# Two low-rank products: by halves of the tokens, or one whole product after the other

**Profile.** One profiled execution on the slowest core, in us unless ns is written; L12 is line 12 of the kernel. 1 busy time (PEld: TensorE's weight loads), 2 busy tenths in 40 slices (PEclk: granted clock), 3 DMA queues, 4 the chain that ended last, 5 costly groups with the idle time before them and its releaser, 6 DMA issues.

```text
span 1949.0 us, 52600 instructions
## 1 busy us (share of the span) xinstructions
PE 1795.5 (92%) x23219; PEld 1450.0 (74%) x23219; DVE 681.0 (35%) x1814; ACT 503.3 (26%) x1207; POOL 100.4 (5%) x155
## 2 busy tenths in 40 slices
PE   5999999988988899999998899999999989999993
PEld 3776777777766578899987764587777778999982
DVE  4340125666664332111012500405887241111105
ACT  2112213333332122111112200314887131111103
POOL 2111100000000002000001000000000001000002
PEclk9999999999999996999999999898999998999997
DMA  8565745333334487899988983444000387999934
GB/s 301 158 239 187 265 130 165 101 101 104 116 115 128 149 255 298 328 409 415 418 326 232 271 153 112 134 120 120 2 2 2 73 339 262 412 414 416 418 141 157
DMA packets 195382, 413.48 MB, mean 212 GB/s; under 512 B 53686, under 2 KB 135314, under 8 KB 186674
## 3 DMA queue, kind: packets, MB, share of 16 engines
q1 hardware_dynamic: 176386, 357.95, 53.5%
q0 software_dynamic: 11040, 39.85, 5.7%
q10 hardware_dynamic: 7760, 12.79, 1.8%
HBM read 356.84 MB, written 57.91 MB: 213 GB/s over the span
## 4 chain that ended last, share of the span: by engine, by line
PE 45%; issue 7%; DVE 5%; DMA 2%; ACT 1%; DVEq 1%; POOL 0%; ACTq 0%; SPq 0%
PE bank L2001 12%; PE bank L1996 6%; PE bank L2014 5%; PE bank L2020 4%; PE bank L1723 3%; PE bank L2869 3%; PE bank L1978 2%; PE bank L2979 1%; PE bank L1989 1%; PE bank L3014 1%; DMA rows<-y_slots,pos 1%; PE bank L2926 1%; DVE region_a L3280 1%; PE bank L2801 1%; PE bank L2101 1%
## 5 line engine op out<-in xcount | busy, mean ns | idle before, releaser
L1996 PE MATMUL bank<-wg,slot_x 128*32 128x384 f32 x1056 | 122.3, 501 | 3.7 <-ACT slot_x L2188 2.4
L1996 PE MATMUL bank<-wu,slot_x 128*32 128x384 f32 x1056 | 120.7, 492 | 4.2 <-issue 4.2
L2001 PE MATMUL bank<-wg,slot_x 128*32 128x128 f32 x1056 | 123.7, 279 | 0.0
L2001 PE MATMUL bank<-wu,slot_x 128*32 128x128 f32 x1056 | 120.9, 275 | 0.0
L2014 PE MATMUL bank<-wd,actT 128*32 128x384 f32 x1056 | 117.5, 486 | 1.3 <-ACT actT L2211 1.3
L2001 PEld LDWEIGHTS bank<-wu,slot_x 128*32 128x32 f32 x1056 | 116.2, 111 | 2.7
L2020 PE MATMUL bank<-wd,actT 128*32 128x256 f32 (+1 forms) x704 | 118.1, 326 | 0.0
L2001 PEld LDWEIGHTS bank<-wg,slot_x 128*32 128x32 f32 x1056 | 116.3, 113 | 1.0
L640 PE MATMUL bank<-xm,wp 128*128 128x272 f32 x480 | 113.3, 395 | 0.0
L640 PEld LDWEIGHTS bank<-xm,wp 128*128 128x128 f32 x480 | 90.2, 190 | 20.7 <-issue 2.7
L2416 DVE TENSOR_TENSOR act<-bank,act 128x384 f32<-128x384 f32 x32 | 17.8, 558 | 250.5 <-PE bank L2001 250.5
(11 more groups left out here) (643 smaller groups left out, 4014.0 us busy)
## 6 DMA issues: line engine op xcount, KB each, us to landing
wg<-in_moe_w_gate_dram SPq DMA_DIRECT2D x22, 2048.0 KB, 11.8
wu<-in_moe_w_up_dram SPq DMA_DIRECT2D x22, 2048.0 KB, 16.4
wd<-in_moe_w_down_dram SPq DMA_DIRECT2D x22, 2048.0 KB, 11.8
xT<-in_ada_w_dram SPq DMA_DIRECT2D x40, 1024.0 KB, 5.8
w<-in_moe_w_gate_dram SPq DMA_DIRECT2D x10, 2048.0 KB, 11.8
fT<-in_moe_w_up_dram SPq DMA_DIRECT2D x10, 2048.0 KB, 16.4
gall<-in_moe_w_down_dram SPq DMA_DIRECT2D x10, 2048.0 KB, 11.5
wp<-in_rwkv_w_rkv_dram SPq DMA_DIRECT2D x24, 512.0 KB, 4.6
```

What stands on the lines that cost most here:

```text
L1996: mm = pe.matmul(ps[32 * j:32 * j + 32, 0:GW], x[:, k, 32 * j:32 * j + 32], w[:, k, 0:GW], start=k == 0, stop=k == KT - 1)
L2001: mm = pe.matmul(ps[96:128, q * 128:(q + 1) * 128], x[:, kk, 32 * q:32 * q + 32], w[:, kk, GW:FF], start=kk == 0, stop=kk == KT - 1)
```

**Old kernel.**

- median of 3 runs: 1950.79 us
- lowest to highest: 1941.21 to 1951.43 us
- profiled execution: 1950.79 us
- its span: 1949.0 us
- TensorE (PE) busy: 1795.5 us, 92% of the span
- PE weight loads (PEld): 1450.0 us, 74%
- VectorE (DVE) busy: 681.0 us, 35%
- ScalarE (ACT) busy: 503.3 us, 26%
- mean granted TensorE clock: 0.965 of full speed

**Computes.**

```python
w = -jax.nn.softplus(-(P['rwkv_w0'][l] + jnp.tanh(xm[3] @ P['rwkv_w1'][l]) @ P['rwkv_w2'][l])) - 0.5
a = jax.nn.sigmoid(P['rwkv_a0'][l] + (xm[4] @ P['rwkv_a1'][l]) @ P['rwkv_a2'][l])
g = jax.nn.sigmoid(xm[5] @ P['rwkv_g1'][l]) @ P['rwkv_g2'][l]
kk = heads(k * P['rwkv_k_k'][l]).astype(jnp.float32)
kk = kk * lax.rsqrt(jnp.maximum(jnp.sum(kk * kk, axis=-1, keepdims=True), 1e-24))
k = k * (1 + (a - 1) * P['rwkv_k_a'][l])
decay = jnp.exp(-jnp.exp(heads(w).astype(jnp.float32)))
y, s = wkv7_scan(heads(r), decay, heads(k), heads(v), -kk, kk * a_h, s0)
```

**Modification.** Step 0 of prep computes the w2 product for both halves of the tokens (banks 5 and 6), takes one Tanh over both banks, then computes the a2 product for both halves in the same banks, and takes one Tanh of that. On PE, w2 stands after `pe_post` and a2 in `pe_second`, after `pe_sample`; before, the two came ahead of and behind `pe_post`. On ACT the step stands after `act_post`; before, it stood ahead of it. DVE starts on the decay once the first Tanh is done. In step 7, the second part of the g2 product of a half now follows at once on its first part.

```diff
--- before.py
+++ after.py
@@ -837,12 +837,8 @@
             pe_states_in(pe, B, 0)
         if s >= 5:
             pe_late_vector(pe, B, -1, 2 * s - 9) if s < 7 else None
-        if s == 0:
-            pe_prep_in(pe, B, 0, 0)
         pe_first(pe, B, 0, -2, -3, s)
         pe_rkv(pe, B, g, 0)
-        if s == 0:
-            pe_prep_in(pe, B, 0, 1)
         if s < 4:
             pe_early_vector(pe, B, -1, s)
         elif s < 6:
@@ -870,12 +866,8 @@
             if s == 5:
                 pe_late_vector(pe, B, it, 1)
                 pe_first(pe, B, a, c, d, s)
-            if s == 0:
-                pe_prep_in(pe, B, a, 0)
             if 0 <= c < PAIRS:
                 pe_post(pe, B, c, s)
-            if s == 0:
-                pe_prep_in(pe, B, a, 1)
             if s == 6:
                 pe_late_vector(pe, B, it, 3)
             if s != 5:
@@ -949,8 +941,6 @@
             if s == 6 and it <= PAIRS:
                 act.wait_ge(S("ada_tr"), late_vector(it))
                 act_ada_row(act, B, late_vector(it), B.adas[2], B.bank[4])
-            if a < PAIRS and s == 0:
-                act_prep_in(act, B, a)
             if 0 <= c < PAIRS:
                 act_post(act, B, c, s)
             if a < PAIRS:
@@ -1017,6 +1007,19 @@
     S, bank, ident = B.sem, B.bank, B.ident
     prep = a < PAIRS
     cs = slice(a * 128, (a + 1) * 128)
+    if prep and s == 0:
+        if a == 0:
+            pe.wait_ge(S("factors_loaded1"), 64)
+            pe.wait_ge(S("lasth_ready"), 2)
+        if a >= 1:
+            pe.wait_ge(S("st_in"), a)
+        if a >= 2:
+            pe.wait_ge(S("st_out_s_ev"), a - 1)
+        if a >= 3:
+            pe.wait_ge(S("st_out_p_ev"), a - 2)
+        for h in range(2):
+            mm = pe.matmul(bank[5 + h][:, 0:HALF], B.w2[:, cs], B.hw[:, half(h)], start=True, stop=True)
+        mm.then_inc(S("prep_mm"), 1)
     if prep and s == 1:
         pe.wait_ge(S("prep_act"), 4 * a + 2)
         for h in range(2):
@@ -1052,30 +1055,8 @@
         cd = slice(d * 128, (d + 1) * 128)
         for h in range(2):
             pe.matmul(bank[5 + h][:, 0:HALF], B.g2[:, cd], B.hg[:, half(h)], start=True, stop=False)
-        for h in range(2):
             mm = pe.matmul(bank[5 + h][:, 0:HALF], B.g2b[:, cd], B.hg2[:, half(h)], start=False, stop=True)
         mm.then_inc(S("tail_mm"), 1)
-
-
-def pe_prep_in(pe, B, a, h):
-
-    S, cs = B.sem, slice(a * 128, (a + 1) * 128)
-    if a >= PAIRS:
-        return
-    if h == 0:
-        if a == 0:
-            pe.wait_ge(S("factors_loaded1"), 64)
-            pe.wait_ge(S("lasth_ready"), 2)
-        if a >= 1:
-            pe.wait_ge(S("st_in"), a)
-        if a >= 2:
-            pe.wait_ge(S("st_out_s_ev"), a - 1)
-        if a >= 3:
-            pe.wait_ge(S("st_out_p_ev"), a - 2)
-    else:
-        pe.wait_ge(S("prep_act"), 4 * a + 1)
-    pe.matmul(B.bank[5][:, 0:HALF], B.w2[:, cs], B.hw[:, half(h)], start=True, stop=True).then_inc(S("prep_mm"), 1)
-    pe.matmul(B.bank[6][:, 0:HALF], B.a2[:, cs], B.ha[:, half(h)], start=True, stop=True).then_inc(S("prep_mm"), 1)
 
 
 def pe_states_in(pe, B, a):
@@ -1092,6 +1073,11 @@
     S, bank, ident = B.sem, B.bank, B.ident
     prep = a < PAIRS
     cs = slice(a * 128, (a + 1) * 128)
+    if prep and s == 0:
+        pe.wait_ge(S("prep_act"), 4 * a + 1)
+        for h in range(2):
+            mm = pe.matmul(bank[5 + h][:, 0:HALF], B.a2[:, cs], B.ha[:, half(h)], start=True, stop=True)
+        mm.then_inc(S("prep_mm"), 1)
     if prep and s == 3:
         pe.wait_ge(S("prep_dve"), 6 * a + 4)
         pe.wait_ge(S("prep_dve"), 6 * a + 5)
@@ -1301,22 +1287,20 @@
                           B.Y0[:].rearrange("p q h i -> p h q i"), ALU.add).then_inc(S("post_dve"), 1)
 
 
-def act_prep_in(act, B, a):
-    S, P = B.sem, B.p
-    if a >= 1:
-        act.wait_ge(S("prep_dve"), 6 * (a - 1) + 6)
-    for h in range(2):
-        act.wait_ge(S("prep_mm"), 6 * a + 2 * h + 2)
-        act.activation(P["sg"][:, half(h)], B.bank[5][:, 0:HALF], ACT.Tanh, bias=B.half_cols[:, 0, a:a + 1], scale=0.5)
-        act.activation(P["ta"][:, half(h)], B.bank[6][:, 0:HALF], ACT.Tanh, bias=B.half_cols[:, 1, a:a + 1], scale=0.5).then_inc(S("prep_act"), 1)
-
-
 def act_prep(act, B, a, s):
     S, P = B.sem, B.p
+    both = lambda t: t.rearrange("p (h t) -> p h t", h=2)
+    col = lambda i: B.half_cols[:, i, a:a + 1]
     if s == 0:
+        act.wait_ge(S("prep_mm"), 4 * a + 1)
+        act.activation(both(P["sg"]), B.ps[:, 5:7, 0:HALF], ACT.Tanh, bias=col(0), scale=0.5).then_inc(S("prep_act"), 1)
+        if a >= 1:
+            act.wait_ge(S("prep_dve"), 6 * (a - 1) + 6)
         act.activation(P["kk"], B.rkv[1][:, a], ACT.Identity, scale=vec(B, "k_k")[:, a:a + 1])
+        act.wait_ge(S("prep_mm"), 4 * a + 2)
+        act.activation(both(P["ta"]), B.ps[:, 5:7, 0:HALF], ACT.Tanh, bias=col(1), scale=0.5).then_inc(S("prep_act"), 1)
         act.drain()
-        act.activation(P["km"], P["ta"], ACT.Identity, bias=B.half_cols[:, 3, a:a + 1], scale=B.half_cols[:, 2, a:a + 1]).then_inc(S("prep_act"), 1)
+        act.activation(P["km"], P["ta"], ACT.Identity, bias=col(3), scale=col(2)).then_inc(S("prep_act"), 1)
     if s == 1:
         act.wait_ge(S("prep_dve"), 6 * a + 1)
         act.activation(P["e1"], P["sg"], ACT.Exp, scale=-LOG_RATE)
@@ -1345,7 +1329,7 @@
     n8 = lambda t: t[:].rearrange("p h q t -> p (h q) t")
     m8 = lambda m: m.unsqueeze(1).to_broadcast([128, 8, CH])
     if s == 0:
-        dve.wait_ge(S("prep_act"), 4 * a + 2)
+        dve.wait_ge(S("prep_act"), 4 * a + 1)
         dve.tensor_scalar(P["sg"], P["sg"], 1.0, None, ALU.add)
         dve.drain()
         dve.tensor_tensor_scan(P["cum"], B.seg_start[:], P["sg"], 0.0, ALU.mult, ALU.add)
@@ -1360,10 +1344,10 @@
         dve.drain()
         dve.scalar_tensor_tensor(out=BK[:, 0, :], in0=r, scalar=vec(B, "r_k")[:, a:a + 1], in1=P["km"], op0=ALU.mult, op1=ALU.mult)\
            .then_inc(S("prep_dve"), 1)
-        dve.wait_ge(S("prep_mm"), 6 * a + 5)
+        dve.wait_ge(S("prep_mm"), 4 * a + 3)
         dve.tensor_tensor(both(P["ta"]), ps[:, 5:7, 0:HALF], both(P["ta"]), ALU.mult).then_inc(S("prep_dve"), 1)
     if s == 2:
-        dve.wait_ge(S("prep_mm"), 6 * a + 6)
+        dve.wait_ge(S("prep_mm"), 4 * a + 4)
         dve.tensor_tensor(both(k), ps[:, 5:7, 0:HALF], both(v), ALU.mult).then_inc(S("prep_dve"), 1)
         dve.wait_ge(S("prep_act"), 4 * a + 4)
         dve.drain()
```

**Outcome.** Run time went up by 0.53%.

The changed kernel is slower: 1960.99 us against 1950.07 us (medians of 22 runs each), a ratio of 1.0053 with a 95% interval of 1.0037 to 1.0069. The profiled execution spans 1958.3 us, 9.3 us more than that of before.

The account below looks back on a forecast made before the run. The prediction took TensorE to bound the kernel where the change acts. Its terms, 5.2 - 3.9 - 1.0, summed to about 0.3 us, rounded to no change: 1951 us, range 1942 to 1957 us.

Parts of the forecast that it names:

- the new order of the g2 products: Step 7, g2 products on TensorE: their order changes, their number does not; no time was put on it.
- The w2 and a2 term: w2 and a2 passes on TensorE no longer overlap: about 2.0 us against 1.32, 0.65 us more per pair, 5.2 us over eight.
- the wait for VectorE's multiply: TensorE idles 1.33 us before L1029, 6.8 us in six times; six times 0.65 us fit inside, 3.9 us back.
- the 1.8 us wait for the first Tanh: TensorE waits once, in the turn without post; the sample products partly fill it, perhaps 1 us back.
- VectorE starts its chain 0.4 us sooner: After one Tanh of 544 columns ending at about 417.1, VectorE's chain starts some 0.4 us before today's 417.61.
- The forecast sum of 0.3 us: Whole kernel: 5.2 us added less 3.9 and 1.0 us regained in waits, about 0.3 us, rounded to no change.

**Why the prediction was wrong.**

The prediction said no change, 1951 us; the change costs 0.53% (interval 0.37 to 0.69%), and 1960.99 us lies outside its range.

**The main cause is the new order of the g2 products, which the prediction counted as nothing.** It said that their order changes and their number does not. Both are true, but the price is in the order, a term put at nothing without a reason. Four passes with 128-row weights followed by four with 32-row weights took 2.39 us up to the multiply that reads them; two and two in alternation took 2.79 us. The two further changes of shape cost 0.2 us each. It is not that the second part follows in the PSUM bank of the first: the change back from 32 to 128 rows goes to the other bank and takes the same 0.65 us from start to start (451.25 to 451.90) as the changes within a bank. The multiply waits for the last product, and TensorE waits 0.9 us for the multiply, so these 0.40 us lie on the path. Over eight turns that makes 3.2 us. With that order alone, everything else as before, the kernel took 1953.16 against 1946.66 us (ratio 1.0030, interval 1.0008 to 1.0052); the complete change took 1954.02 us on that chip (1.0043). With that order alone undone in the changed kernel, it took 1953.01 against 1949.64 us of the kernel before (1.0019). The two intervals overlap, so the division into two thirds and one third is not sharp.

The Trainium skill, page "TensorEngine Tiling (Array Packing)", section "Key Properties", states that changing the tiling mode, not just the tile, drains TensorE. The trace agrees in that each further change between these two shapes costs 0.2 us.

**The second missing term is the clock.** The forecast priced every turn at full clock. At full clock the turn came out about as forecast: four turns of the changed kernel in two traces are on average 0.1 us longer than the same turns before (46.95 against 46.91 us in one of them). That is luck, since the g2 order adds 0.4 us that the forecast lacks, so something else in the turn made up most of it; with that order undone the turn of 46.95 us took 46.67 us. What made it up was not separated, as single turns differ by up to 0.5 us between traces.

What did change is how much ran at half clock. The stage of the head pairs spent 34.9 us at half clock instead of 13.7 us, and it became 15.0 us longer. The 21.2 us more at half clock cost up to half of themselves, 10.6 us, since TensorE bounds the stage. The other 4.4 us are not simply the g2 price of 3.2 us and a rest, since most of that price was made up elsewhere in the turns at full clock; how they divide was not settled.

One trace can mislead here. The traces with the old g2 order, five kernels, had 6.8 to 20.5 us at half clock; the three with the new one 34.1 to 41.0 us. Falls of the clock within 5 us after the start of the g2 products number ten in the three traces with the new order and four in the five with the old one; why was not tested. Over all executions the effect is smaller than in the traces: the mean clock was 0.9653 for the changed kernel and 0.9664 for the g2 order alone, against 0.9677 for the kernel before on the same chip. Taken one by one, these differences are about as large as their uncertainty (0.0024 with 0.0024, 0.0013 with 0.0017); both kernels with the new order together lie 0.0019 lower, uncertain by 0.0017. Within the 55 executions of the changed kernel, 0.001 of clock went with 1.6 us. By that estimate the clock accounts for about 3.8 us of the 9.2 us between the means on that chip, and for 2 of 5.9 us of the g2 order alone. So what is shown is the cost of the g2 order as a whole, 5.9 us between the means, and its 0.4 us per turn at its place; that the clock has a part in it is likely, and the size of that part is rough.

**The w2 and a2 term was right in its mechanism.** The prediction said that their passes no longer overlap, that this adds 0.65 us per pair (measured 2.2 against 1.32 us, 0.9), and that most of it vanishes in the wait for VectorE's multiply. That wait fell from 6.8 to 3.4 us, and the 1.8 us wait for the first Tanh vanished. It also said that VectorE starts its chain 0.4 us sooner; it was 0.54 us, but VectorE then waited for post, so nothing came of it. The forecast sum of 0.3 us was too small. With the measured terms it is 7.2 us for the passes less 3.4 and 1.8 us of waits, 2.0 us, and with the g2 order undone 3.4 us remained (interval 0.4 to 7.0 us). What the difference consists of was not separated. Half clock just behind the new w2 products (below) shows in that trace, but the mean clock of those executions was no lower than that of the kernel before.

**A cause that fell.** The first explanation after the result was that the change makes TensorE busier and that a busier TensorE is granted less clock. Filling three of its waits per turn with idle matmuls made TensorE 16 us busier, and the kernel faster, 1944.0 against 1949.64 us, at a mean clock of 0.9692 instead of 0.9663. The Trainium skill, page "TensorE: Matmul & The Clock Gate", section "What's actually happening", says that the default state is throttled and activity releases it; that run agrees in direction. The falls told at the end, with TensorE busy ahead of them, show that its waits are not all that counts here.

**What to carry to other kernels.**

Count the changes of weight shape (rows of the array) and not only the passes: keep products of one shape together, here 0.2 us for each further change between 128 and 32 rows, on a path where nothing hid them. When a change moves small products about in a stage bound by TensorE, compare the granted clock of the stage over many executions as well as the length of a turn at full clock. A single trace shows where the clock fell, but its amount varies.

**What the runs showed of the hardware that was not expected.**

The clock also fell in stretches in which TensorE was not idle at all. The windows table of the changed kernel around such a spell:

```profile
457.00:460.30 3.30, 3.30 (x87) 3.17 (x83) 0.00 (x0) 1.57 (x3) 0.00 (x0) 1.00 0.70 120
460.30:463.70 3.40, 3.40 (x60) 2.72 (x60) 1.32 (x2) 2.38 (x3) 0.00 (x0) 1.00 0.22 48
463.70:467.10 3.40, 3.40 (x50) 2.75 (x51) 3.09 (x9) 1.55 (x2) 0.00 (x0) 0.50 0.00 0
```

TensorE is busy in all of each row, and the clock goes from 2.4 to 1.2 GHz at 463.7 us. What it did before the fall is in its timeline:

```profile
460.34 1.18 PE L1021 MATMUL bank<-hwa,wa 64*128 64x272 f32 x4
...
461.99 1.05 PE L1439 MATMUL bank<-AR,STs 64*64 64x8 f32 x32
462.98 1.47 PE L1079 MATMUL bank<-hwa,wa 64*128 64x272 f32 x4
```

The w2 product fills 64 rows of the array with nothing beside it, the sample products are 8 columns wide, and a2 again has 64 rows. The three traces in which w2 and a2 stand apart have ten falls 8.0 to 9.3 us into a turn that applies w2, which is this place; the five in which they run side by side have none there. In nine of the ten, TensorE has no wait over 0.1 us in the 7 us before the fall, in the tenth one of 0.26 us. The spells that begin there make up 10.2 to 17.1 us of half clock in each of the three traces, 13.7 of the 34.9 us of the changed kernel. What in this row of products goes with the fall was not tested by itself.
